# Delta rule: sums of squares from a rounded part and its difference, with the squares in full on GpSimd

## The diff under test

In the delta rule, GpSimd squares q and k in float32 into `gs`. ScalarE squares them too, but writes them rounded into `gs_hi`. VectorE subtracts the two and writes the difference, rounded, into `gs_lo`, at the end of the turn's input steps. TensorE sums `gs_hi` with a rounded matrix of ones in the first step, then computes the gate rows, and adds the sum of `gs_lo` one step later; the pause before the key and query products is one step shorter, so that they stay in the step where they were. VectorE scales the queries in the same step as the keys. `gs_lo` lies over `gs` and `gs_hi` over `gr`. In the HGRN part, the group of VectorE operations that makes a head's output comes two steps later.

```diff
--- before.py
+++ after.py
@@ -193,8 +193,11 @@
                 spp = sb("spp", [P, 2, 2, 384], F32R, st2)
             with ExitStack() as st2:
                 gy = sb("gy", [P, 3, 2 * T], F32, st2)
-                gs = sb("gs", [P, 4 * T], F32, st2)
-                gr = sb("gr", [P, 4 * T], F32, st2)
+                with ExitStack() as st3:
+                    gs = sb("gs", [P, 4 * T], F32, st3)
+                    gr = sb("gr", [P, 4 * T], F32, st3)
+                gs_lo = sb("gs_lo", [P, 4 * T], F32R, st2)
+                gs_hi = sb("gs_hi", [P, 4 * T], F32R, st2)
                 vb = sb("vb", [P, 4, P], F32, st2)
                 kbe = sb("kbe", [P, 2, P], F32, st2)
                 ktl = sb("ktl", [P, 2, P], F32, st2)
@@ -303,10 +306,11 @@
         gd_vec_in = Steps(sem("gd_vec_in"), names("q0 q1 q2 q3 k0 k1 k2 k3 v0 v1 v2 v3"))
         gd_vec = Steps(sem("gd_vec"), names(
             "d k q Tm TT nl0 nl tt0 at0 at qd t0 t1 tt1 t2 tt2 t3 tt3 t4 tt4 t5 tt5 tt6 S"))
-        gd_pool = Steps(sem("gd_pool"), names("z1 z2 z3 z4 z5 z6"))
+        gd_pool = Steps(sem("gd_pool"), names("sq z1 z2 z3 z4 z5 z6"))
+        gd_vec_low = Steps(sem("gd_vec_low"), names("sql"))
         gd_vec_out = Steps(sem("gd_vec_out"), names("og os hi lo"))
         gd_pe = Steps(sem("gd_pe"), names(
-            "ssq rows kk y0 tr y1 z1 y2 z2 y3 z3 y4 z4 y5 z5 y6 z6 uw S"))
+            "rows ssq kk y0 tr y1 z1 y2 z2 y3 z3 y4 z4 y5 z5 y6 z6 uw S"))
         gd_pe_out = Steps(sem("gd_pe_out"), names("vn o os"))
         xa_act = Steps(sem("xa_act"), names("e0 e1 t0 t1 hi0 hi1"))
         xa_vec = Steps(sem("xa_vec"), names("mx0 nmx0 mx1 nmx1 rs0 p0 rs1 p1 lo0 lo1"))
@@ -1294,7 +1298,7 @@
             nc.vector.tensor_tensor(sql, out_sq, sqh.bitcast(F32),
                                     ALU.subtract).then_inc(hg_vec_out.sem, 1)
 
-        def hg_vector_gain(dve, turn, par, steps=6):
+        def hg_vector_gain(dve, turn, par, steps=8):
             n = hin[:, par]
             yield from pause(steps)
             dve.wait_ge(hg_act_out.sem, hg_act_out.count("or", turn))
@@ -1760,6 +1764,10 @@
             taps(2, 0)
             yield
             taps(2, 2)
+            yield
+            dve.wait_ge(gd_act_in.sem, gd_act_in.count("sqk", t))
+            dve.wait_ge(gd_pool.sem, gd_pool.count("sq", t))
+            nc.vector.tensor_tensor(gs_lo[:], gs[:], gs_hi[:].bitcast(F32), ALU.subtract).then_inc(gd_vec_low.sem, 1)
 
         def gd_vector(dve, t, par):
             flat = "p a b -> p (a b)"
@@ -1772,9 +1780,9 @@
             ins.then_inc(gd_vec.sem, 1)
             dve.wait_ge(gd_act.sem, gd_act.count("r", t))
             nc.vector.tensor_tensor(gy[:, 1], gy[:, 1], gr[:, 2 * T:4 * T], ALU.mult).then_inc(gd_vec.sem, 1)
-            yield
             nc.vector.scalar_tensor_tensor(gy[:, 0], gy[:, 0], float(P) ** -0.5, gr[:, 0:2 * T],
                                            ALU.mult, ALU.mult).then_inc(gd_vec.sem, 1)
+            yield
             nc.vector.tensor_copy(Tm[:], ident.unsqueeze(1).broadcast_to([P, 4, P])).then_inc(gd_vec.sem, 1)
             nc.vector.tensor_copy(TT[:], ident.unsqueeze(1).broadcast_to([P, 4, P])).then_inc(gd_vec.sem, 1)
             yield
@@ -1849,7 +1857,7 @@
             act.wait_ge(gd_vec_in.sem, gd_vec_in.count("v3", t))
             nc.scalar.activation(gy[:], gy[:], ACT.Silu).then_inc(gd_act_in.sem, 1)
             act.wait_ge(gd_act_in.sem, gd_act_in.count("silu", t))
-            nc.scalar.activation(gs[:], gy[:, 0:2, :].rearrange("p a b -> p (a b)"), ACT.Square).then_inc(gd_act_in.sem, 1)
+            nc.scalar.activation(gs_hi[:], gy[:, 0:2, :].rearrange("p a b -> p (a b)"), ACT.Square).then_inc(gd_act_in.sem, 1)
             nc.scalar.preload_act_table(ACT.Ln)
 
         def gd_scalar(act, t, par):
@@ -1922,14 +1930,19 @@
             else:
                 pe.wait_ge(gd_vec_out.sem, gd_vec_out.count("og", t - 1))
             for b in range(2):
-                mm = nc.tensor.matmul(ps[:, b, :], ones, gs[:, b * 2 * T:(b + 1) * 2 * T], start=True, stop=True)
-            mm.then_inc(gd_pe.sem, 1)
+                nc.tensor.matmul(ps[:, b, :], sums_r[:, 0], gs_hi[:, b * 2 * T:(b + 1) * 2 * T], start=True, stop=False)
             pe.wait_ge(gt_vec.sem, gt_vec.count("rl"))
             for h in range(2):
                 mm = nc.tensor.matmul(ps[:, 2 + h, :], head_at[:, 2 * t + h:2 * t + h + 1].broadcast_to([P, P]),
                                       gb_rows[:], start=True, stop=True)
             mm.then_inc(gd_pe.sem, 1)
-            yield from pause(4)
+            yield
+            pe.wait_ge(gd_vec_low.sem, gd_vec_low.count("sql", t))
+            for b in range(2):
+                mm = nc.tensor.matmul(ps[:, b, :], sums_r[:, 0], gs_lo[:, b * 2 * T:(b + 1) * 2 * T], start=False,
+                                      stop=True)
+            mm.then_inc(gd_pe.sem, 1)
+            yield from pause(3)
             pe.wait_ge(gd_vec.sem, gd_vec.count("k", t))
             for a in range(4):
                 nc.tensor.matmul(ps[:, 0, col(a)], gy[:, 1, col(a)], gy[:, 1, col(a)], start=True, stop=True)
@@ -2377,7 +2390,7 @@
         @block.vector
         def _(dve):
             nc.vector.memset(KM[:, 0, 0:P], 0.0).then_inc(zeros_set, 1)
-            for s in (norm_vec, hg_vec_in, hg_vec, hg_vec_out, *mlp_vec, gt_vec, sb_vec, gd_vec_in, gd_vec, gd_vec_out, xa_vec):
+            for s in (norm_vec, hg_vec_in, hg_vec, hg_vec_out, *mlp_vec, gt_vec, sb_vec, gd_vec_in, gd_vec_low, gd_vec, gd_vec_out, xa_vec):
                 dve.sem_inc(s.sem, 1)
             dve.sem_inc(lo_ready, SLOTS)
             dve.sem_inc(evac, 2)
@@ -2465,6 +2478,9 @@
             pool.dma_start(gaw[:], gates).then_inc(gate_in, 16)
             pool.dma_start(neg[:], consts[:, 4 * P + 2 * T:4 * P + 2 * T + 384]).then_inc(neg_in, 16)
             for t in range(4):
+                pool.wait_ge(gd_act_in.sem, gd_act_in.count("silu", t))
+                pairs = gy[:, 0:2, :].rearrange("p a b -> p (a b)")
+                nc.gpsimd.tensor_tensor(gs[:], pairs, pairs, ALU.mult).then_inc(gd_pool.sem, 1)
                 if t == 3:
                     pool.wait_ge(evac, GROUP_AT["mix"] + 27 + 3)
                     pool.dma_start(memr[:], memT).then_inc(mem_in, 16)
```

## The program it belongs to

```python
def l2norm(x):
    return x * lax.rsqrt(jnp.sum(x * x, axis=-1, keepdims=True) + EPS)
...
def gated_deltanet(q, k, v, z, b_logit, a_logit, conv_w, a_log, dt_bias, norm_g):
    ...
    qkv = jax.nn.silu(causal_dwconv(qkv, conv_w.astype(jnp.float32)))
    q, k, v = jnp.split(qkv, 3, axis=-1)
    heads = lambda t: t.reshape(bsz, s, GDN_HEADS, HEAD_DIM)
    q = l2norm(heads(q)) * (HEAD_DIM ** -0.5)
    k = l2norm(heads(k))
    v = heads(v)
    beta = jax.nn.sigmoid(b_logit.astype(jnp.float32))
    g = -jnp.exp(a_log.astype(jnp.float32)) * jax.nn.softplus(
        a_logit.astype(jnp.float32) + dt_bias.astype(jnp.float32))
    o = gated_delta_rule(q, k, v, beta, g)
    o = rmsnorm_2(o, norm_g) * jax.nn.silu(heads(z.astype(jnp.float32)))
    return o.reshape(bsz, s, GDN_WIDTH)
...
def first_block(x, ...):
    h = rmsnorm(x, norm_pre_mix[i])
    m = hgrn2_mixer(h, ...)                      # 16 heads of 128
    x = x + rmsnorm(m, norm_post_mix[i])
    h = rmsnorm(x, norm_pre_ffn[i])
    x = x + rmsnorm(conv_ffn(h, ...), norm_post_ffn[i])
    return x

def second_block(x, mem, ...):
    h = rmsnorm_2(x, mix_norm[l])
    proj = h @ w_in[l]
    ...
    sb_out = stick_breaking_attention(sb_heads(sq), sb_heads(sk), sb_heads(sv))   # 8 heads
    gdn_out = gated_deltanet(gq, gk, gv, gz, gb, ga, ...)                         # 8 heads
    x = x + jnp.concatenate([sb_out, gdn_out], axis=-1) @ w_out[l]
    x = x + memory_cross_attention(rmsnorm_2(x, xattn_norm[l]), mem_n, ...)
    x = x + conv_ffn_2(rmsnorm_2(x, ffn_norm[l]), ...)
    return rmsnorm_2(x, final_norm)
```

## Where the time went without the edit

| | us |
|---|---|
| median of 3 runs | 2716.32 (2714.78 to 2717.01) |
| the profiled execution's own time | 2713.94 |
| its span in the profile | 2712.1 |
| TensorE busy | 2697.8 (99%) |
| VectorE busy | 1962.5 (72%) |
| ScalarE busy | 1332.3 (49%) |
| GpSimd busy | 89.7 (3%) |
| mean granted TensorE clock | 0.999 |

### One profiled run, no edit

The page is one execution under the profiler, slowest core; times in us unless marked ns, Lnnn a source line. Parts: engine busy times, 40 slices in busy tenths (PEclk is TensorE's granted clock), DMA queues, the critical chain, the costliest instruction groups (busy, mean ns, idle before and its releaser), DMA issues.

```text
span 2712.1 us, 47409 instructions
## 1 busy us (share of the span) xinstructions
PE 2697.8 (99%) x17614; PEld 2295.9 (85%) x17614; DVE 1962.5 (72%) x2716; ACT 1332.3 (49%) x1676; POOL 89.7 (3%) x106
## 2 busy tenths in 40 slices
PE   9999999999999999999999999999999999999998
PEld 8888888888888888888888888878888888888887
DVE  6888888868888888644466677767678888885444
ACT  6455555455444444433465556665554444443443
POOL 0111111100000000000000000000000000000000
PEclk9999999999999999999999999999999999999999
DMA  7554455464555555655645544345455555555554
GB/s 243 175 168 164 164 164 169 158 202 156 186 186 190 190 190 190 186 190 189 218 144 171 171 146 136 133 167 183 148 185 194 189 191 186 186 186 193 186 184 151
DMA packets 136197, 481.68 MB, mean 178 GB/s; under 512 B 14880, under 2 KB 19120, under 8 KB 135680
## 3 DMA queue, kind: packets, MB, share of 16 engines
q1 hardware_dynamic: 134160, 472.06, 52.8%
q0 software_dynamic: 1376, 7.46, 0.8%
q10 hardware_dynamic: 528, 0.26, 0.0%
HBM read 477.63 MB, written 2.10 MB: 177 GB/s over the span
## 4 chain that ended last, share of the span: by engine, by line
PE 93%; DVE 3%; ACT 2%; issue 1%; DMA 1%; POOL 0%; DVEq 0%; SPq 0%; ACTq 0%
PE acc L418 37%; PE acc L420 19%; PE acc L441 8%; PE acc L443 8%; PE acc L442 8%; PE acc L389 4%; PE acc L391 2%; DVE wts L336 1%; ACT wts L330 1%; PE ps L716 1%; PE ps L1380 1%; PE acc L903 1%; PE acc L536 0%; PE ps L1968 0%; PE ps L1961 0%
## 5 line engine op out<-in xcount | busy, mean ns | idle before, releaser
L418 PE MATMUL acc<-hs,wts 128*128 128x512 f32 x4640 | 1632.7, 395 | 0.1
L336 DVE TENSOR_TENSOR wts<-raw,wts 128x1024 fp32r<-128x1024 f32 x888 | 1059.9, 1224 | 541.1 <-ACT wts L330 540.6
L330 ACT ACTIVATE wts<-raw 128x1024 fp32r<-128x1024 f32 x888 | 911.9, 1054 | 863.1 <-PE acc L420 376.6
L420 PE MATMUL acc<-hs,wts 128*128 128x256 f32 x4640 | 1297.2, 280 | 0.0
L418 PEld LDWEIGHTS acc<-hs,wts 128*128 128x128 f32 x4640 | 871.0, 188 | 195.0 <-DVE wts L336 1.5
L420 PEld LDWEIGHTS acc<-hs,wts 128*128 128x128 f32 x4640 | 871.7, 188 | 1.0 <-issue 0.7
L441 PE MATMUL acc<-wts,acts 128*128 128x512 f32 x688 | 275.0, 400 | 0.6 <-DVE wts L336 0.6
L443 PE MATMUL acc<-wts,acts 128*128 128x512 f32 x688 | 271.1, 394 | 0.0
L442 PE MATMUL acc<-wts,acts 128*128 128x512 f32 x688 | 269.8, 392 | 0.0
L344 ACT ACTIVATE half<-acc 128x512 f32<-128x512 f32 x161 | 95.4, 593 | 158.3 <-PE acc L420 139.5
L443 PEld LDWEIGHTS acc<-wts,acts 128*128 128x128 f32 x688 | 129.1, 188 | 33.4
(11 more groups left out here) (354 smaller groups left out, 2123.8 us busy)
## 6 DMA issues: line engine op xcount, KB each, us to landing
raw<-stream SPq DMA_DIRECT2D x888, 512.0 KB, 4.2
xf<-xT SPq DMA_DIRECT2D x8, 256.0 KB, 6.4
raw<-stream SPq DMA_DIRECT2D x8, 256.0 KB, 6.3
fw<-stream POOLq DMA_DIRECT2D x2, 1024.0 KB, 6.3
fm<-memT POOLq DMA_DIRECT2D x2, 1024.0 KB, 9.4
memr<-memT POOLq DMA_DIRECT2D x1, 2048.0 KB, 10.1
outT<-memr SPq DMA_DIRECT2D x7, 256.0 KB, 2.9
KQ<-masks POOLq DMA_DIRECT2D x1, 448.0 KB, 5.4
```

The lines of the kernel that those rows point to most:

```text
L330: nc.scalar.activation(whi[:, b, :], raw[:, b, :], ACT.Copy).then_inc(hi_ready, 1)
L336: nc.vector.tensor_tensor(wlo[:, b, :], raw[:, b, :], whi[:, b, :].bitcast(F32), ALU.subtract).then_inc(lo_ready, 1)
L418: nc.tensor.matmul(acc[:, 2 * par + n, :], whi[:, b, c:c + P], src[:, kt, :], start=start, stop=False)
L420: mm = nc.tensor.matmul(acc[:, 2 * par + n, 0:T], wlo[:, b, c:c + P], src[:, kt, 0:T], start=False, stop=stop)
```

## Expected

TensorE was taken to bound the kernel everywhere, delta rule included. Savings of 3.2 us on products in four turns plus about 0.5 us were summed as some 3.5 us, giving 2712.8 us, range 2709.5 to 2716.5.

## On the chip

The kernel needs nearly the same time, 0.25% more.

| | before | changed kernel |
|---|---|---|
| median | 2716.03 us (2714.15 to 2717.91, 8 runs) | 2722.24 us (2721.16 to 2726.37, 8 runs) |
| span of the profiled execution | 2712.1 us | 2720.1 us |
| TensorE busy | 2697.8 us | 2701.8 us |
| mean granted clock | 0.999 | 0.998 |

The ratio is 1.0025, with a 95% interval of 1.0016 to 1.0034. The change made the kernel slower by 6.2 us.

A forecast was written before the change was run, and what follows sets the result against it.

The forecast's parts named there:

- the overlap: Delta rule: VectorE's 1.2 us difference fits its 4.35 us idle; ready at 1575 to 1576.5, TensorE wants it about 1576.9.
- The step on other waits: TensorE: only its own instructions and waits reaching it count; waits total about 9 us, 1.3 us touching the changed code.
- the 1.3 us for the scaled queries: TensorE's wait at key and query products: should mostly go, but keys may wait a little; 0 to 1.3 us gained.
- The slower way that was named: GpSimd over 5 us for squares, VectorE stuck before weight differences, TensorE waits 2 to 3 us a turn; 2722 us; slower 0.06.
- the lower bound of 2 to 3.5 us: GpSimd's squares of q and k: 1024 products should take 2 to 3.5 us, from SiLU's end at 1571.8 us.
- Four rounded products in place of two in float32: TensorE, each delta-rule turn: 0.92 us added for 1.72 us removed, saving 0.8 us a turn.
- 3.2 and about 0.5 us: Delta rule: 3.2 us saved on products in four turns, plus about 0.5, summed as some 3.5 us or 0.13%.
- The later HGRN output group: HGRN part, two steps later: moves VectorE work against which TensorE doesn't wait.

## Afterwards

### Why the prediction was wrong

The forecast was 2712.8 us, some 3.5 us less than before, with a range of 2709.5 to 2716.5; the kernel took 2722.24 us against 2716.03 before, 6.2 us slower.

**The main cause.** VectorE works through its queue in order. The new difference of squares stands there ahead of the output group of the turn before, in the same step. The difference waits for GpSimd's squares, which start only when SiLU has ended, so VectorE sits idle for 3.63 us, and the output group starts 4.8 us later than before (1637.83 us against 1633.01). Its first operation is the last reader of the PSUM bank into which TensorE sums the next squares; In the kernel before it was over some 2.5 us ahead of the sums; now TensorE waits 2.3 us for it by the profile, in three of the four turns (the first has no output group ahead of it). With only the difference moved behind the output group, the kernel took 2711.88 us: 10.4 us less than with the change as made, and 4.1 us less than the kernel before, 2715.98 us in that comparison (ratio 0.9984, 0.9975 to 0.9993). With GpSimd's multiplication done twice each of the three waits grew from 2.3 to 4.3 us, and the kernel took 2731.05 us.

**The second cost.** Behind two of the three waits the granted clock stood at 0.50, the lower of its two levels (1.2 of 2.4 GHz), for about 3.4 us, though TensorE was busy again. With ten further products on TensorE in place of each idle stretch the clock stayed at 1.00, and the kernel took 2718.54 us, 3.7 us less in spite of the additional work. So the 10.4 us that the order is worth are, to 0.3 us, three waits of about 2.5 us (7.5 us) and two falls of 1.6 us (3.2 us). The Trainium skill's page "TensorE: Matmul & The Clock Gate", section "HAM oscillation — how this bites in real kernels", describes a kernel in which waits for transfers throttled the clock again, so that the products behind them started cold; these two stretches at 0.50 agree with it, while the equally long wait of the last turn, with 1.00 behind it, shows that it doesn't happen each time. Why it stayed away there is open; TensorE's work around that wait is another, the products with the output weights.

**The step that failed** is the overlap: "VectorE sat idle 4.35 us just where the difference is put, so its 1.2 us fits." The 4.35 us were read at turn 0, the first of the four. That is the only turn without a delta rule ahead of it, so without an output group; there the difference was ready at 1575.35 us, in time, as forecast. In turns 1 to 3 this idle time is filled in part by that group (in turn 1 of the kernel before, VectorE's idle stretch behind it was 2.46 us), and the question was not whether VectorE had 1.2 us to spare, but what stands behind the new wait in its queue, and who waits for that. The forecast put this at nothing; it cost three waits of 2.3 us and two falls of the clock. The wait for the bank is in the code of both kernels, directly ahead of the sums. It didn't show among the waits because it was met some 2.5 us early.

**The step on other waits.** The prediction held that only a wait that reaches TensorE can matter, which is right, and that the largest near the change was the 1.3 us for the scaled queries. It took the list of waits for the list of things that can wait. A wait that ends early has no row.

**The slower way that was named.** As the strongest way to a slower kernel the prediction had GpSimd needing over 5 us for the squares, VectorE then late with the weight differences, and TensorE waiting 2 to 3 us in each turn, about 2722 us, with a chance of 0.06 for any slower outcome. That is the measured time by another mechanism, so the agreement is in part luck. GpSimd needed 1.9 us, 0.1 us less than the lower bound of 2 to 3.5 us, and TensorE had no wait at the weight products there. The 2 to 3 us were right in three of four turns; where they would arise wasn't, and the clock's part was not in it.

**What held.** Four rounded products in place of two in float32 were worth 0.76 us in turn 0, where 0.8 was forecast, and the wait of 1.3 us for the queries is gone. A part of it is given back: the keys come later behind the sums, and small waits leave 0.33 us of gain in turn 0. With the order mended the delta-rule stretch is 2.4 us shorter than before (235.92 against 238.35 us from the first sums to the last output sums). Forecast were 3.2 and about 0.5 us, which was carried on as 3.5 though it makes 3.7. So the total of 2711.88 us lies near the forecast 2712.8 in part by luck: some 1.7 us of the 4.1 us gained are not from this stretch.

**What stays open.** The later HGRN output group was taken to cost nothing. In the pair of traces the time ahead of the delta rule differs by 0.28 us, but in the four changed kernels, which are alike up to there, the first sums start between 1573.80 and 1576.46 us, so a single pair doesn't show a difference of a microsecond. The medians say more: each of the four is 1.3 to 1.7 us faster against the kernel before than its delta-rule stretch accounts for, and behind that stretch the traces agree within 0.6 us. That would be a gain ahead of the delta rule, where the later HGRN group is what differs; no run changed that group alone, so it isn't shown.

### What to carry to other kernels

An operation that waits for a further engine should stand in its queue behind those that free something, not ahead of them, even where the engine has idle time; ask of each new wait what stands behind it in the queue and whose buffer that is. Read the idle time of an engine in a steady turn, not in the first, and look in the code for the waits that are met early, since a profile lists only those that weren't. On TensorE price a wait of some microseconds with the stretch of halved clock that can follow it, here 1.6 us on top of 2.5.

### What the runs showed of the hardware

Waits of the same length didn't have the same price: of three of TensorE's waits of 2.3 us two were followed by some 3.4 us at a granted clock of 0.50, the third by none. Of three of 4.3 us all had a clock of 0.50 behind them; in the third the clock fell before TensorE went on, and this fall cost 2.25 us, against 1.6 us for each of the two behind waits of 2.3 us.

VectorE's subtraction of two tiles in SBUF (512 elements in each of 128 partitions) took 2.27 us instead of 0.69 where it began at 1635.27 us, just after GpSimd had begun to multiply two SBUF tiles (1635.02 us, 1.97 us long); the same happened in each of the three turns in which the two met (2.26 to 2.27 us), and in the fourth, without GpSimd beside it, it took 0.69 us. The Trainium skill's page "SBUF — State Buffer", section "Who interferes with whom", says that a VectorE instruction with two SBUF inputs contends with a GpSimd instruction that reads SBUF, and calls such contention an exclusive lock in which the order of issue decides who blocks. The trace agrees to 0.14 us: 0.69 us after the end of the multiplication at 1636.99 us would be 1637.68 us, and the subtraction ended at 1637.54 us.
